# A stick-breaking attention's block sums taken out in two parts, and a new column budget for its Softplus steps

### What does this kernel compute?

```python
logits = einsum('bqhd,bkhd->bhqk', q[:, q0:kend], k[:, :kend]) * scale
mask = ki < qi
log_fail = where(mask, log_sigmoid(-logits), 0.0)           # -softplus(logits)
between = cumsum(log_fail, axis=3, reverse=True) - log_fail # sum over later keys
w = where(mask, exp(log_sigmoid(logits) + between), 0.0)
out = einsum('bhqk,bkhd->bqhd', w, v[:, :kend])
```

### What was edited?

A unit of more than eight blocks takes its sums out twice: when block 8 is folded, the rows of blocks 8 and up are copied and written, and the accumulation goes on to block 0, after which the rows of blocks 0 to 7 are copied and written from a carry tile of their own. Folding of blocks below 8 waits for the first copy (`part_out`), and an Exp block waits only for the writes of its own part. A fold that closes either part is scheduled as soon as it is ready. Besides, the background columns credited to a Softplus step of w queries are no longer 2 w but 3 w - 60, less an allowance for the folds and the SSD matmuls of this step (`room`); 512 more on the first step of a phase as before.

```diff
-                    blocks.append(dict(..., n=nblk))
+                    blocks.append(dict(..., n_blocks=nblk,
+                                       part=int(nblk > 8 and c < 8), closes=c == 0 or (nblk > 8 and c == 8)))
...
-        if len(ready) < atleast and not any(T["c"] == 0 for T in ready):
+        if len(ready) < atleast and not any(T["closes"] for T in ready):
             return
...
+    def room(T, folding, m):
+        w = 512 - T["q0"]
+        cols = 3 * w - 60
+        if folding:
+            cols -= 240 + sum(min(280, 532 - X["q0"]) for X in folding)
+        for n, c, g in m:
+            cols -= {"scores": 280, "yoff": 530, "state": 530, "diag": 600, "tr": 1100}.get(n, 0) if not idle(n, c) else 0
+        return cols
...
         if grp and ph == 0:
-            bg_step(S.bg_f, grp[0]["hp"], 2 * (512 - grp[0]["q0"]) + (512 if first else 0))
-            if queue:
-                run_micro(S.micro_f, queue.pop(0))
+            m = queue.pop(0) if queue else []
+            bg_step(S.bg_f, grp[0]["hp"], room(grp[0], S.folds, m) + (512 if first else 0))
+            run_micro(S.micro_f, m)
...
-    carry = [sb("carry%d" % u, [128, 256], BF16) for u in range(2)]
+    carry = [sb("carry%d" % i, [128, 256], BF16) for i in range(3)]
...
+    def carry_of(T):
+        return 2 * T["part"] if T["n_blocks"] > 8 else 1
...
             if T["idx"] > 0:
-                pe.wait_ge(*d_carry[T["u"]].at((T["hp"], T["Q"], 3)))
+                pe.wait_ge(*d_carry[carry_of(T)].at((T["hp"], T["Q"], 3)))
...
+            if T["part"]:
+                pe.wait_ge(*part_out.at((hp, Q)))
...
-                                   stop=(c == 0), skip_group_check=True)
-            if c == 0:
-                ins.then_inc(*filled[4].up(("fold", hp, Q)))
+                                   stop=T["closes"], skip_group_check=True)
+            if T["closes"]:
+                ins.then_inc(*filled[4].up(("fold", hp, Q, c)))
...
-                    e.tensor_copy(out=carry[u][:], in_=ps[4][:, 0:256]).then_inc(*emptied[4].v.up(("fold", hp, Q)))
+                    ins = e.tensor_copy(out=carry[k][:], in_=ps[4][:, 0:256])
+                    if T["c"]:
+                        ins.then_inc(*part_out.up((hp, Q)))
+                    else:
+                        ins.then_inc(*emptied[4].v.up(("fold", hp, Q)))
...
+                    end = T["n_blocks"] - 1 if c or T["n_blocks"] <= 8 else 8
...
-                        e.dma_start(out=spt[127:128, T["slot"]:T["slot"] + n - 1, a_, q_:q_ + 256],
-                                    in_=carry[u][32 * x:32 * x + n - 1, :]).then_inc(*d_carry[u].up((hp, Q, x), 16))
+                        e.dma_start(out=spt[127:128, T["slot"]:T["slot"] + end - c, a_, q_:q_ + 256],
+                                    in_=carry[k][32 * x + c:32 * x + end, :]).then_inc(*d_carry[k].up((hp, Q, x), 16))
```

More of the change, by code:

```diff
@@ L232, in plan_attention @@
                     i = c - 4 * Q
-                    blocks.append(dict(hp=hp, Q=Q, u=u, idx=idx, c=c, i=i, q0=max(i, 0) * 128, slot=base + c, n=nblk))
+                    blocks.append(dict(hp=hp, Q=Q, u=u, idx=idx, c=c, i=i, q0=max(i, 0) * 128, slot=base + c, n_blocks=nblk,
+                                       part=int(nblk > 8 and c < 8), closes=c == 0 or (nblk > 8 and c == 8)))
                 base += nblk
@@ L242, in plan_attention @@
     for n, T in enumerate(tasks):
-        T["blocks"] = T["n"]
         T["n"] = n
@@ L586, in program @@
     logits, weighed, masked, valued = sig("logits"), sig("weighed"), sig("masked"), sig("valued")
-    d_fold, d_carry = sig("d_fold"), [sig("d_carry%d" % u) for u in range(2)]
+    d_fold, d_carry, part_out = sig("d_fold"), [sig("d_carry%d" % i) for i in range(3)], sig("part_out")
     og_out = sig("og_out")
@@ L1412, in folded @@
             for T in seq:
-                if T["c"] == 0:
-                    hp, Q, u = T["hp"], T["Q"], T["u"]
-                    dve.wait_ge(*filled[4].at(("fold", hp, Q)))
+                if T["closes"]:
+                    hp, Q, k = T["hp"], T["Q"], carry_of(T)
+                    dve.wait_ge(*filled[4].at(("fold", hp, Q, T["c"])))
                     if (hp, Q) not in ((0, 3), (0, 0)):
-                        dve.wait_ge(*d_carry[u].at(carry_before(hp, Q) + (3,)))
-                    e.tensor_copy(out=carry[u][:], in_=ps[4][:, 0:256]).then_inc(*emptied[4].v.up(("fold", hp, Q)))
+                        dve.wait_ge(*d_carry[k].at(carry_before(hp, Q) + (3,)))
+                    ins = e.tensor_copy(out=carry[k][:], in_=ps[4][:, 0:256])
[3 more added lines that the diff above has]
+                        ins.then_inc(*emptied[4].v.up(("fold", hp, Q)))
         for S in P.steps:
@@ L1745, in sync @@
             for T in S.folds:
-                if T["c"] == 0:
-                    hp, Q, u, n = T["hp"], T["Q"], T["u"], T["blocks"]
-                    sp.wait_ge(*emptied[4].at(("fold", hp, Q)))
+                if T["closes"]:
+                    hp, Q, c, k = T["hp"], T["Q"], T["c"], carry_of(T)
+                    end = T["n_blocks"] - 1 if c or T["n_blocks"] <= 8 else 8
+                    if c:
+                        sp.wait_ge(*part_out.at((hp, Q)))
+                    else:
+                        sp.wait_ge(*emptied[4].at(("fold", hp, Q)))
                     for x in range(4):
                         a_, q_ = x // 2, 256 * (x % 2)
-                        e.dma_start(out=spt[127:128, T["slot"]:T["slot"] + n - 1, a_, q_:q_ + 256],
-                                    in_=carry[u][32 * x:32 * x + n - 1, :]).then_inc(*d_carry[u].up((hp, Q, x), 16))
+                        e.dma_start(out=spt[127:128, T["slot"]:T["slot"] + end - c, a_, q_:q_ + 256],
+                                    in_=carry[k][32 * x + c:32 * x + end, :]).then_inc(*d_carry[k].up((hp, Q, x), 16))
             for T in S.posts:
```

### What did one profiled run look like?

The page is one execution under the profiler, slowest core; times in us unless marked ns, Lnnn a source line. Parts: engine busy times, 40 slices in busy tenths (PEclk is TensorE's granted clock), DMA queues, the critical chain, the costliest instruction groups (busy, mean ns, idle before and its releaser), DMA issues.

```text
span 1340.2 us, 23675 instructions; the slowest of 8 cores (1331.5 to 1340.2 us)
## 1 busy us (share of the span) xinstructions
PE 1217.7 (91%) x7812; PEld 499.2 (37%) x7812; DVE 689.4 (51%) x1085; ACT 846.6 (63%) x1078; POOL 115.1 (9%) x201
## 2 busy tenths in 40 slices
PE   3899999989899799898999988998989889999997
PEld 1444445322334233234332334332324334444443
DVE  2459874565475375466466556556431232233366
ACT  3637763888788688788887877887875211112232
POOL 2300010000000001000000000000002111200022
PEclk9999999999999899999999999998989999999999
DMA  9746676323031223131311141123009833481643
GB/s 240 147 78 105 101 126 157 50 51 73 34 84 41 49 68 57 46 75 40 64 59 36 48 90 50 34 67 76 31 17 232 130 32 32 41 101 16 190 156 157
DMA packets 134821, 110.04 MB, mean 82 GB/s; under 512 B 85936, under 2 KB 115248, under 8 KB 134704
## 3 DMA queue, kind: packets, MB, share of 16 engines
q1 hardware_dynamic: 69920, 84.04, 20.8%
q0 software_dynamic: 64784, 24.48, 17.1%
HBM read 103.94 MB, written 28.44 MB: 99 GB/s over the span
## 4 chain that ended last, share of the span: by engine, by line
PE 68%; ACT 12%; issue 9%; DMA 5%; DVE 4%; SPq 2%; POOL 1%; ACTq 0%; DVEq 0%; POOLq 0%
PE ps L825 9%; PE ps L959 8%; PE ps L844 7%; PE ps L693 7%; ACT wtb L1126 6%; PE ps L643 6%; PE ps L951 4%; PE ps L974 4%; PE ps L944 4%; PE ps L657 3%; PE ps L689 3%; PE ps L924 3%; PE ps L893 3%; PE ps L864 2%; DMA spt<-carry 2%
## 5 line engine op out<-in xcount | busy, mean ns | idle before, releaser
L1126 ACT ACTIVATE wtb<-ps 128x1024 bf16<-128x1024 f32 (+2 forms) x320 | 272.3, 898 | 87.2 <-PE ps L825 53.4
L1126 ACT ACTIVATE spt<-ps 128x1024 bf16<-128x1024 f32 (+2 forms) x320 | 269.6, 896 | 46.0 <-PE ps L825 44.1
L825 PE MATMUL ps<-qT,kT 64*128 64x512 bf16 (+3 forms) x1280 | 218.2, 357 | 25.1 <-ACT wtb L1126 11.6
L844 PE MATMUL ps<-spt,cb 128*128 128x512 bf16 (+3 forms) x640 | 179.0, 363 | 34.2 <-DMA spt<-carry 23.8
L693 PE MATMUL ps<-hT,wst 128*128 128x512 bf16 x512 | 161.3, 396 | 0.0
L1153 ACT ACTIVATE gs<-ps,bgate 128x512 f32<-128x512 f32 x64 | 43.9, 687 | 183.7 <-PE ps L959 183.7
L825 PEld LDWEIGHTS ps<-qT,kT 64*128 64x128 bf16 x1280 | 62.8, 93 | 207.4 <-issue 201.3
L1476 DVE TENSOR_TENSOR tt<-ps,gs 128x512 f32<-128x512 f32 x64 | 44.2, 691 | 175.4 <-ACT gs L1153 175.4
L959 PE MATMUL ps<-hT,wst 128*128 128x512 bf16 x512 | 116.8, 382 | 0.0
L893 PE MATMUL ps<-wtb,vtok 128*64 128x512 bf16 (+3 forms) x640 | 90.6, 361 | 0.9 <-ACT wtb L1126 0.5
L844 PEld LDWEIGHTS ps<-spt,cb 128*128 128x128 bf16 x640 | 40.3, 99 | 136.1 <-issue 130.3
(11 more groups left out here) (146 smaller groups left out, 1470.0 us busy)
## 6 DMA issues: line engine op xcount, KB each, us to landing
seg<-cs_rows SPq DMA_DIRECT2D x32, 512.0 KB, 4.0
wst<-w_in POOLq DMA_DIRECT2D x32, 256.0 KB, 6.4
wst<-w_in POOLq DMA_DIRECT2D x5, 1024.0 KB, 13.7
region<-x SPq DMA_DIRECT2D x8, 512.0 KB, 13.4
xmore<-x SPq DMA_DIRECT2D x8, 512.0 KB, 14.1
sz_rows<-zst SPq DMA_DIRECT2D x32, 128.0 KB, 5.0
xs_rows<-xst SPq DMA_DIRECT2D x16, 256.0 KB, 3.2
xsc<-xs_rows SPq DMA_DIRECT2D x16, 256.0 KB, 3.0
```

The source lines that it names most:

```text
L825: ins = e.matmul(ps[b0 + a_][:, q0:512], lhsT=kT[par][pr, c * 128:(c + 1) * 128], rhs=qT[par][pr, Q * 512 + q0:(Q + 1) * 512], start=opens ...
L844: ins = e.matmul(ps[b0 + a_][:, q0:512], lhsT=CB(CI_NEGGE), rhs=sap[:, a_, :], start=opens, stop=not opens, skip_group_check=True)
L1126: e.activation(out=dst, in_=psall[:, b0:b0 + 2, q0:512], func=fn).then_inc(*weighed.up(n))
```

### How long did it take before?

| what | value |
|---|---|
| time, median of 3 runs | 1344.31 us (1343.99 to 1344.89) |
| profiled execution's own time | 1341.72 us |
| span of the slowest core in that profile | 1340.2 us (cores 1331.5 to 1340.2) |
| TensorE (PE) busy | 1217.7 us, 91% |
| ScalarE (ACT) busy | 846.6 us, 63% |
| VectorE (DVE) busy | 689.4 us, 51% |
| mean granted TensorE clock, by core | 0.975 to 0.982 of full speed |

### Did it help?

Change in run time: -2.7%.

The changed kernel takes 1307.74 us (median of 4 runs, 1306.68 to 1308.44), against 1344.15 us for the kernel before in the same comparison: ratio 0.973, 95% interval 0.9713 to 0.9747, 36.4 us faster. The prediction was 1324 us, with a range of 1313 to 1337 us; the direction was right, and the gain was almost twice the forecast and outside the range.

What follows compares the result with a forecast made beforehand. The prediction took TensorE to bound the attention stretch, from about 244 to 1000 us. From 1344.3 us it took 17.5 for the transfer wait and 4 for Softplus waits, and added 1 for the first copy: 1324 us, between 1313 and 1337.

Steps and rivals of the forecast that it cites:

- The transfer wait: Starts of Exp phases in long units: TensorE's 23.8 us wait for the carry transfer, of which 17 to 18 us go.
- What comes back: Folds: some 6 us return as the short unit waits for the bank to empty; 1 us waiting for the first copy.
- The step that failed: Sum over the attention stretch: 1344.3 - 17.5 - 4 + 1 = 1324, with 17.5 us for the carry gaps.
- The column budget: Softplus steps: thinning background work where folds or SSD matmuls run saves about 4 of TensorE's 10.3 us waiting for Softplus results.
- The strongest way to the other side: Long units: projections pile up before Exp, late copies stall folds 32 times, eating the gain and 4 us: 1348 us; slower 0.07.

### Why was the prediction right in direction and too small?

The main cause of the measured 36.4 us is the early transfer of the sums of blocks 8 and up. It took away nine standstills of TensorE at the starts of the Exp phases, 23.8 us in all, and with them the time at 1.2 GHz that followed them. With this transfer awaited again as late as before and all else kept, the changed kernel took 1338.5 us instead of 1307.7 us, beside 1342.2 us for the kernel before: 3.7 us of the gain were left.

- **The transfer wait.** The prediction saw the chain of copy, four issues and landing before the second Exp block, and said that the split takes it off the path. That was right: of the 23.8 us of this wait 0.3 us are left in the changed kernel.
- **What comes back.** It expected 6 us to return as the short unit's folds waiting for the bank to be emptied, and 1 us as folds waiting for the first copy. It was the other way round: 7.0 us of folds behind the first copy, and no wait for the bank that the trace shows. The net of the two, 17.5 us less 1 us, was met, 16.5 us by the waits (23.8 - 0.3 - 7.0), but by luck: two errors of about 6 us cancelled. The eight new waits all lie in the units of 12 blocks. There block 8 is the last diagonal block and becomes ready to fold in the same step as block 7, by the rule in `folds` (three tasks behind for a diagonal block, two for the others), so block 7's fold follows at once and has to wait for the copy, as here in the kernel after (timeline: start us, us, what, idle time before and what ended it):

```profile
370.96 0.56 PE L880 MATMUL ps<-spt,fold_c 128*32 128x128 bf16 x12
...
371.94 0.42 DVE L1434 CAST carry<-ps 128x256 bf16<-128x256 f32 x1
...
372.50 0.29 PE L880 MATMUL ps<-spt,fold_c 128*32 128x256 bf16 x4 [0.97 <-DVE carry L1434]
```

The twelve matmuls are the four diagonal blocks (2, 2, 4 and 4), the four behind the copy are block 7.

- **The step that failed.** The sum priced each gap at its own length, and had no term for what a gap does to the matmuls behind it. With the gaps filled by throwaway matmuls in the kernel before, the transfer landing as late as ever, the time fell by 11.0 us (interval 8.2 to 12.5 us, from the ratio's 0.9907 to 0.9939). That is the missing term; with it the prediction's sum would have been about 1313 us. The split with the old column budget gave 26.3 us; less these 11.0 us, 15.3 us remain for the shorter chain, close to the 16.3 us by which its waits fell (23.8 gone, 7.5 new). The warning was in the numbers of the kernel before: a mean granted clock of 0.975 to 0.982 with TensorE busy nearly everywhere hides stretches at a lower clock, here at half speed. The Trainium skill, in "TensorE: Matmul & The Clock Gate", section "HAM oscillation — how this bites in real kernels", tells of a kernel in which each wait for a transfer throttles TensorE, so that the next piece of work starts cold. The trace of the kernel before agrees: in its longest gap, 6.2 us, the clock fell to 0.50 within the wait and stayed there for 6 us behind it.
- **The column budget.** It was expected to give 4 us, out of the 10.3 us that TensorE waits for Softplus results. Put alone into the kernel before, it gave 6.8 us (4.4 to 8.5 us by its interval). The mechanism named is a part of it at most: with the budget alone those waits fell by 2.4 us (11.5 to 9.1 us from 226 to 1003 us), and in the full change they hardly moved (10.3 to 10.1 us). What moved more is ScalarE's wait for Softplus logits, 44.1 to 18.0 us with the budget alone. How that becomes 6.8 us of a stretch in which TensorE is the busiest engine is not settled. The carry gaps and the clock are not the way: in the mean of all eight cores the transfer wait was 22.0 us before and 23.3 us with the budget, and the time lost to a lower clock 21.8 and 23.3 us.
- **The strongest way to the other side**, 32 stalls of the folds and a slower kernel, did not come: there are eight such waits of 0.75 to 1.17 us.

The sum by runs: clock 11.0, shorter chain 15.3, budget 6.8, together 33.1 of 36.4 us. The last 3 us are put down to no cause; the two parts together may do a little more than each alone, or the comparisons, made on different occasions, differ by as much.

The clock's loss has to be read with care. The sum of (1 - clock) over all windows, 25.6 us before and 6.8 us with the gaps filled, makes the clock worth 18.8 us, and the filled kernel won only 11.0 us. About 4 of the 25.6 us lie in time in which TensorE stood still, so that they are in the length of the gap already, and the core shown is the one that lost most. With each window of 0.5 us weighted by TensorE's busy share, the mean loss of the eight cores is 17.9 us before and 4.6 us with the filling, 13.3 us less. The filling, 23.4 us with 2.1 us of wait left, overshoots the 22.0 us of the mean gap time by 3.5 us. That leaves an estimate of 9.8 us, and the attention stretch, from the start of the first Softplus to that of the last Exp, is 9.5 us shorter in the mean of the cores (769.5 to 760.0 us).

The same working fits the full change: 14.9 us of waits less (22.0 gone, 0.1 left, 7.0 new) and 13.6 us of weighted clock loss less (17.9 to 4.3) make 28.5 of the 33.1 us by which the mean stretch shortened (769.5 to 736.4 us). The other 4.6 us are about what the budget alone took off its stretch, 5.2 us.

### What carries over to other kernels?

Where an engine's granted clock falls when it stands still, price a gap at its length plus the slow work behind it: here 23.8 us of gaps carried another 11 us. Read the clock in short windows around every gap before summing, count only the time in which the engine works, and test its price by filling the gap with throwaway work, which separates it from the wait. And a result that is needed at the very start of the next phase can leave in parts, the first needed first; look then at which work the early copy makes wait, since the closing block and the next may become ready together.

### What did the runs show of the hardware?

The gap of 6.2 us was not the only one with a price: a wait of 2.03 us was followed by half speed too. In the kernel before it ended at 782.76 us; TensorE in windows of 2 us around it (window, its us, busy us and matmuls, granted clock):

```profile
778.00:780.00 2.00, 1.88 (x16) 1.00 0.97 123
780.00:782.00 2.00, 0.73 (x14) 1.00 1.23 226
782.00:784.00 2.00, 1.24 (x11) 0.96 1.16 245
784.00:786.00 2.00, 2.00 (x10) 0.50 0.89 227
```

The clock fell to 1.2 GHz only when TensorE was already at work again, and the work of the next microseconds paid for the pause. Matmuls of constants, whose results nothing reads, held the clock at 2.4 GHz through the eight gaps that they filled, of 1.9 to 6.2 us: in the attention stretch of that kernel's trace the clock is low only near 250, 298 and 964 us, where nothing was filled.

Two low stretches are left in the kernel after, near 295 and 940 us, neither behind a transfer wait; the kernel before has them too, near 295 and 975 us. They lose 5.1 us in either kernel, which is all that is left after the change. Where the first begins, TensorE had no long gap behind it, but three short waits in a row, of 0.63, 0.51 and 0.89 us, for Softplus results on VectorE and ScalarE.
